# A two-layer network with experts: VectorE and ScalarE steps of the recurrence unit reordered, and other small moves up to the expert rounds

### What is the reference?

```python
def mixer_cd(h, w_in, conv_w, conv_b, gate_a_w, gate_a_b, gate_x_w, gate_x_b, lam, sconv_w, w_out):
    xc, yc, bd, cd, hd = split_cols(h @ w_in, CD_SIZES)
    xc = causal_dwconv(xc, conv_w, conv_b)
    xblk = xc.reshape(Bsz, T, LRU_BLOCKS, LRU_BW)
    r = jax.nn.sigmoid((jnp.einsum('btni,nij->btnj', xblk, gate_a_w).reshape(Bsz, T, LRU_WIDTH)
                        + gate_a_b).astype(jnp.float32))
    i = jax.nn.sigmoid((jnp.einsum('btni,nij->btnj', xblk, gate_x_w).reshape(Bsz, T, LRU_WIDTH)
                        + gate_x_b).astype(jnp.float32))
    log_a = -LRU_C * r * jax.nn.softplus(-lam.astype(jnp.float32))
    a = jnp.exp(log_a)
    b = jnp.sqrt(-jnp.expm1(2.0 * log_a)) * (i * xc.astype(jnp.float32))
    _, hs = lax.associative_scan(lru_combine, (a, b), axis=1)
    yc_out = hs.astype(h.dtype) * jax.nn.gelu(yc)
    yd_out = bd * causal_dwconv(cd * hd, sconv_w)
    return jnp.concatenate([yc_out, yd_out], axis=-1) @ w_out
...
def moe_swiglu(h, router_w, router_b, wg, wu, wd):
    logits = (h @ router_w).astype(jnp.float32) + router_b.astype(jnp.float32)
    top_val, top_idx = lax.top_k(logits, TOP_K)
    top_w = jax.nn.softmax(top_val, axis=-1)
    gates = jnp.sum(jax.nn.one_hot(top_idx, N_EXPERTS, dtype=jnp.float32) * top_w[..., None], axis=-2)
    for e in range(N_EXPERTS):
        out = out + gates[..., e:e + 1] * swiglu(h, wg[e], wu[e], wd[e])
    return out
```

### Which lines change?

In the recurrence unit VectorE does the convolution tiles before the weight splits of the next chunk, alternates scan pairs with weight splits, and sums two modulation slabs at another place. ScalarE takes the square root before the casts of chunk 6, and interleaves its casts of the scan's product. TensorE gets pairs of matmuls on constants whose result is not used, at three places, and two of the router's counting matmuls stand behind the signal that VectorE waits for. Ahead of the rounds VectorE splits the second half of the first tokens, which GpSimd did. In the rounds the modulation of the next tokens, eight tiles by VectorE at step 36, becomes one tile each by VectorE and ScalarE at steps 33 to 36, and the low half of the tokens is made at steps 38 and 39.

```diff
+            def stay_awake(bank, n):
+                for _ in range(n):
+                    pe.matmul(ps[:, bank, :], ident, consts[:, 0:512], start=True, stop=True)
             def turn_normed(u):
+                if u == 4:
+                    stay_awake(0, 2)
...
                     if (t, k) == (0, 4):
+                        stay_awake(7, 2)
                         turn_token(5, 1)
...
             mm.then_inc(sem("routed"), 1)
+            stay_awake(7, 2)
             pe.wait_ge(sem("vector2"), 4)
...
-            pe.matmul(ps[:, 1, 8:16], con("until"), mask[:, 1, :], start=False, stop=True)
-            pe.matmul(ps[:, 1, 16:24], ones, mask[:, 0, :], start=True, stop=False)
-            pe.matmul(ps[:, 1, 16:24], ones, mask[:, 1, :], start=False, stop=True).then_inc(sem("routed"), 1)
+            pe.matmul(ps[:, 1, 8:16], con("until"), mask[:, 1, :], start=False, stop=True).then_inc(sem("routed"), 1)
+            pe.matmul(ps[:, 7, 0:8], ones, mask[:, 0, :], start=True, stop=False)
+            pe.matmul(ps[:, 7, 0:8], ones, mask[:, 1, :], start=False, stop=True).then_inc(sem("routed"), 1)
...
 (ScalarE, recurrence unit)
+                elif c == 5:
+                    act.wait_ge(sem("vector2"), 3)
+                    f(A(LR, KT * S), A(LR, KT * S), ACT.Sqrt, sem("scalar2"))
+                    feed(after, 0, 3)
+                elif c == 6:
+                    for i in range(3):
+                        feed(after, i, i + 1)
+                        cd_high(i + 1, A(LH + 512 * i, 512), 2 * i)
                 else:
                     feed(after, 0, 3)
-                if c == 5:
-                    act.wait_ge(sem("vector2"), 3)
-                    f(A(LR, KT * S), A(LR, KT * S), ACT.Sqrt, sem("scalar2"))
...
 (ScalarE, rounds)
+            def modulated(n, k):
+                act.wait_ge(sem("gathered"), n)
+                nc.scalar.activation(A(EG, KT, P)[:, k, :], ps[:, 0, k * P:(k + 1) * P], ACT.Identity,
+                                     scale=shift[:, 1, k:k + 1], bias=shift[:, 1, KT + k:KT + k + 1])
+                    if 33 <= m < 37:
+                        modulated(i + 3, m - 33)
...
 (VectorE, recurrence unit)
-            slab_at = (7, 9, 9, 9, 12, 12, 12, 13)
+            slab_at = (7, 9, 9, 11, 13, 13, 13, 14)
+            def scan_pair(i):
+                L.settle()
+                for n in (2 * i, 2 * i + 1):
+                    L(V.tensor_tensor_scan(H[:, n, :], Aa[:, n, :], I_[:, n, :], 0.0, ALU.mult, ALU.add))
+                L.settle()
+                two = A(LH + 512 * i, 512)
+                tt(two, two, A(LY + 512 * i, 512), ALU.mult, sem("cd_product"))
...
+                elif c == 5:
                     dve.wait_ge(sem("scalar2"), 3)
                     L.settle()
                     tt(If, If, Rf, ALU.mult)
-                    for i in range(4):
-                        (the scan pair, as above)
+                    for i in range(3):
+                        scan_pair(i)
+                        feed(after, i, i + 1)
+                    feed(after, 3)
+                    cd_low(1, A(LH, 512), 0)
+                    feed(cd_out, 0, 1)
+                    scan_pair(3)
+                elif c == 6:
+                    for i in range(1, 4):
+                        feed(after, i, i + 1)
+                        cd_low(i + 1, A(LH + 512 * i, 512), 2 * i)
+                else:
+                    if c in (1, 2):
+                        for tile in range(4 * c - 4, 4 * c):
+                            conv_tile(tile)
                         L.settle()
+                        L(V.memset(small[:, 638:639], 0.0), sem("vector2"))
+                    feed(after)
...
+            feed(cd_out + 1, 0, 1)
             yd = B3[:, 8:12, :]
             conv(pad, yd, 3, "sconv_w_2", 4, 4)
+            feed(cd_out + 1, 1, 2)
             L.settle()
             tt(yd, yd, B3[:, 0:4, :], ALU.mult, sem("cd_product"))
-            feed(cd_out + 1)
-            for j in range(13, 16):
+            feed(cd_out + 1, 2)
+            for j in range(14, 16):
                 slab_add(5, j)
...
 (VectorE, ahead of the rounds and in them)
+            dve.wait_ge(sem("gathered_ready"), 2)
+            dve.wait_ge(sem("tokens_low"), 1)
+            V.tensor_copy(tokens_hl[:, 0, 4:8], gathered[:, 4:8]).then_inc(sem("tokens_high"), 1)
+            dve.wait_ge(sem("tokens_high"), 2)
+            V.tensor_tensor(tokens_hl[:, 1, 4:8], gathered[:, 4:8], tokens_hl[:, 0, 4:8].bitcast(F32), ALU.subtract
+                            ).then_inc(sem("tokens_low"), 1)
...
-                    if m == 36:
-                        modulate(i + 3, range(KT))
-                    if m == 38:
-                        gathered_low(i + 3)
+                    if 33 <= m < 37:
+                        ins = modulate(i + 3, (m - 29,))
+                        if m == 36:
+                            ins.then_inc(sem("gathered_ready"), 1)
+                    if m in (38, 39):
+                        gathered_low(i + 3, slice(4 * (m - 38), 4 * (m - 37)))
```

More of the change, by code:

```diff
@@ L642, in _ @@
                                                 ).then_inc(sem("kv_scaled"), 1)
[L644 to L650, removed]
+            four = slice(0, 4)
+            pool.wait_ge(sem("gathered_ready"), 1)
+            nc.gpsimd.tensor_copy(tokens_hl[:, 0, four], A(EG, KT, P)[:, four]).then_inc(sem("tokens_high"), 1)
+            pool.wait_ge(sem("tokens_high"), 1)
+            nc.gpsimd.tensor_tensor(tokens_hl[:, 1, four], A(EG, KT, P)[:, four], tokens_hl[:, 0, four].bitcast(F32),
+                                    ALU.subtract).then_inc(sem("tokens_low"), 1)
             pool.wait_ge(sem("vector2"), 6)
@@ L2213, in _ @@
                     lru_sigmoid("lru_x", range(4, 8))
+                elif c == 5:
[6 more added lines that the diff above has]
+                        cd_high(i + 1, A(LH + 512 * i, 512), 2 * i)
                 else:
                     feed(after, 0, 3)
-                if c == 5:
-                    act.wait_ge(sem("vector2"), 3)
-                    f(A(LR, KT * S), A(LR, KT * S), ACT.Sqrt, sem("scalar2"))
-                if c == 6:
-                    for i in range(2):
-                        cd_high(i + 1, A(LH + 512 * i, 512), 2 * i)
                 for j in range(2):
@@ L2238, in _ @@
                 feed(after, 3)
-            for i in range(2, 4):
-                cd_high(i + 1, A(LH + 512 * i, 512), 2 * i)
+            cd_high(4, A(LH + 1536, 512), 6)
             feed(cd_out + 1)
@@ L2286, in _ @@
                                        ).then_inc(sem("hidden_copied"), 1)
+                    if 33 <= m < 37:
+                        modulated(i + 3, m - 33)
                     if m == 37:
+                        act.wait_ge(sem("high_ready"), i * E_STEPS + (m + 1))
                         gathered_high(i + 3)
@@ L3113, in _ @@
                     tt(If, If, Rf, ALU.mult)
-                    for i in range(4):
-                        L.settle()
[L3116 to L3124, removed]
+                    for i in range(3):
+                        scan_pair(i)
+                        feed(after, i, i + 1)
+                    feed(after, 3)
+                    cd_low(1, A(LH, 512), 0)
[9 more added lines that the diff above has]
+                            conv_tile(tile)
+                        L.settle()
+                        L(V.memset(small[:, 638:639], 0.0), sem("vector2"))
+                    feed(after)
                 for j in range(slab_at[c], slab_at[c + 1]):
                     slab_add(5, j)
-            for i in range(2, 4):
-                cd_low(i + 1, A(LH + 512 * i, 512), 2 * i)
             dve.wait_ge(sem("cd_out1"), 14)
@@ L3161, in _ @@
                 L.settle()
-                tt(eq, lg, top[i].unsqueeze(2).broadcast_to([P, 2, 8]), ALU.is_equal)
-                L.settle()
-                tt(eq, eq, rank, ALU.mult)
+                for t in range(TT):
+                    stt(eq[:, t, :], lg[:, t, :], top[i][:, t:t + 1], con("eight_down"), ALU.is_equal, ALU.mult)
                 L.settle()
@@ L3183, in _ @@
                 ts(slot_of[:, :, r * EXPERTS:(r + 1) * EXPERTS], lg, -1.0 - P * r, ALU.add)
-            L(V.tensor_reduce(best[:, 0:1], ps[:, 1, 16:24], AX.X, ALU.max))
             L.settle()
@@ L3195, in _ @@
             build_selection(0).then_inc(sem("selected"), 1)
+            dve.wait_ge(sem("routed"), 3)
+            L(V.tensor_reduce(best[:, 0:1], ps[:, 7, 0:8], AX.X, ALU.max))
+            L.settle()
             ts(best[:, 1:2], best[:, 0:1], P + 0.5, ALU.is_gt, 1.0 * EXPERTS, ALU.mult)
@@ L3225, in modulate, with gathered_low @@
                                           shift[:, 1, k:k + 1], shift[:, 1, KT + k:KT + k + 1], ALU.mult, ALU.add)
-                ins.then_inc(sem("gathered_ready"), 1)
-            def gathered_low(n):
+                return ins
+            def gathered_low(n, four):
```

(11 more changed lines are left out.)

### What does the profiler show before the change?

The page is one execution under the profiler, slowest core; times in us unless marked ns, Lnnn a source line. Parts: engine busy times, 40 slices in busy tenths (PEclk is TensorE's granted clock), DMA queues, the critical chain, the costliest instruction groups (busy, mean ns, idle before and its releaser), DMA issues.

```text
span 2247.1 us, 30592 instructions
## 1 busy us (share of the span) xinstructions
PE 2146.3 (96%) x11791; PEld 1814.0 (81%) x11791; DVE 1740.4 (77%) x1712; ACT 1337.1 (60%) x1418; POOL 112.2 (5%) x141
## 2 busy tenths in 40 slices
PE   6999999999999999999988899999999999999995
PEld 5977897789888686998887688888888888888884
DVE  6466668777765665677868798889989989898996
ACT  4754445555434423443673677777777777777774
POOL 2000000000010010001000100000000000000000
PEclk8999999999999999999999899999999999999998
DMA  9754654457776302867744799999999999999994
GB/s 330 261 192 156 229 188 155 178 207 258 285 264 250 134 29 76 297 234 299 254 172 172 274 381 362 393 353 391 357 389 361 385 372 379 380 363 393 357 390 159
DMA packets 249440, 621.27 MB, mean 276 GB/s; under 512 B 13658, under 2 KB 22213, under 8 KB 249285
## 3 DMA queue, kind: packets, MB, share of 16 engines
q1 hardware_dynamic: 229444, 530.28, 64.6%
q0 software_dynamic: 16864, 81.86, 10.3%
q10 hardware_dynamic: 3042, 7.88, 0.9%
HBM read 611.60 MB, written 12.58 MB: 278 GB/s over the span
## 4 chain that ended last, share of the span: by engine, by line
PE 77%; DVE 13%; ACT 4%; DMA 2%; issue 2%; ACTq 0%; DVEq 0%; POOL 0%; POOLq 0%
PE ps L1556 24%; PE ps L720 14%; PE ps L1561 12%; PE ps L762 8%; PE ps L743 5%; DVE ada L2315 3%; DVE ring_low L2306 2%; ACT w_high L2273 2%; PE ps L818 2%; DVE arena L2315 2%; DVE arena L2306 1%; PE ps L1527 1%; DVE w_low L3263 1%; DVE arena L3224 1%; PE ps L1347 1%
## 5 line engine op out<-in xcount | busy, mean ns | idle before, releaser
L3263 DVE TENSOR_TENSOR w_low<-ring,w_high 128x2048 fp32r<-128x2048 f32 x288 | 656.0, 2292 | 85.4 <-PE ps L1561 65.5
L2273 ACT CAST w_high<-ring 128x2048 fp32r<-128x2048 f32 x288 | 548.1, 1909 | 194.0 <-PE ps L1561 177.8
L1605 ACT CAST part_high<-ring 128x1024 fp32r<-128x1024 f32 x287 | 297.3, 1048 | 308.9 <-PE ps L762 128.6
L2306 DVE TENSOR_TENSOR ring_low<-ring,part_high 128x1024 fp32r<-128x1024 f32 x287 | 340.9, 1218 | 153.3 <-ACT part_high L1605 151.5
L1556 PE MATMUL ps<-w_high,tokens_hl 128*128 128x512 f32 x1792 | 448.0, 392 | 1.8 <-POOL tokens_hl L649 1.7
L1556 PEld LDWEIGHTS ps<-w_high,tokens_hl 128*128 128x128 f32 x1792 | 333.3, 188 | 70.7 <-ACT w_high L2273 2.8
L762 PE MATMUL ps<-part_high,arena_split 128*128 128x512 f32 x752 | 238.8, 398 | 7.5 <-DVE arena_split L2306 3.3
L1561 PE MATMUL ps<-w_low,tokens_hl 128*128 128x512 f32 x896 | 240.8, 390 | 0.8 <-DVE w_low L3263 0.8
L1556 PE MATMUL ps<-w_high,hidden_hl 128*128 128x512 f32 x896 | 224.4, 393 | 0.0
L1561 PEld LDWEIGHTS ps<-w_low,tokens_hl 128*128 128x128 f32 x896 | 167.8, 188 | 37.9 <-DVE w_low L3263 2.6
L1556 PEld LDWEIGHTS ps<-w_high,hidden_hl 128*128 128x128 f32 x896 | 166.4, 188 | 34.2
(11 more groups left out here) (292 smaller groups left out, 2438.1 us busy)
## 6 DMA issues: line engine op xcount, KB each, us to landing
ring<-in_moe_w_gate SPq DMA_DIRECT2D x96, 1024.0 KB, 8.0
ring<-in_moe_w_up SPq DMA_DIRECT2D x96, 1024.0 KB, 8.1
ring<-in_moe_w_down SPq DMA_DIRECT2D x96, 1024.0 KB, 6.8
slab<-in_ada_w POOLq DMA_DIRECT2D x64, 768.0 KB, 5.4
ring<-in_w_in SPq DMA_DIRECT2D x22, 2048.0 KB, 8.0
ring<-in_w_ff SPq DMA_DIRECT2D x16, 2048.0 KB, 8.7
hT<-in_moe_w_up SPq DMA_DIRECT2D x16, 1024.0 KB, 7.9
hT<-in_moe_w_gate SPq DMA_DIRECT2D x16, 1024.0 KB, 8.7
```

Of the source, the lines that this page charges most:

```text
L1605: L(nc.scalar.copy(o, i), s)
L2273: nc.scalar.copy(high, whole).then_inc(sem("high_ready"), 1)
L2306: L(V.tensor_tensor(o, a, b, op), s)
L3263: V.tensor_tensor(low, whole, high.bitcast(F32), ALU.subtract).then_inc(sem("low_ready"), 1)
```

### What were the times without the change?

| | |
|---|---|
| median of three runs | 2248.99 us (2243.76 to 2251.31) |
| profiled execution | 2248.96 us, span 2247.1 us |
| TensorE matmuls busy | 2146.3 us (96%) |
| VectorE busy | 1740.4 us (77%) |
| ScalarE busy | 1337.1 us (60%) |
| GpSimd busy | 112.2 us (5%) |
| mean granted TensorE clock | 0.981 |

### Faster or slower?

New time over old: 0.9899, so faster.

The changed kernel took 2227.49 us (median of four, 2221.97 to 2231.10) against 2246.70 us for the kernel before (median of four); the ratio is 0.9899, with a 95% interval of 0.9879 to 0.9919. (The ratio is not the quotient of these two medians, which is 0.9914; by the ratio the gain is 22.7 us.)

What follows compares the result with a forecast made beforehand. The prediction took TensorE, busy 96% of the span, as the bound, so only its stops could give time. Terms 2 + 1.5 + 5.2 + 1 + 2 + 1.5 = 13.2 us off 2248.99 us gave 2236 us, between 2229 and 2244 us.

Steps and rivals of the forecast that it cites:

- the rounds: Expert rounds: spreading the modulation over four steps and two engines wins at most 2.6 us; 1.5 us taken.
- The recurrence unit: Unit where most of TensorE's idle time lies; its terms were 2, 1.5, 5.2, 1 and 2 us.
- The convolution ahead of the weight splits: Before the first gate product's second half: product starts 3.5 us earlier, new wait in the chunk before; 2 us kept.
- the clock behind it (1.5 us): Gate product matmuls after the first stop: a shorter stop keeps the clock, about 1.5 us more.
- The scan pairs alternated with splits: Recurrence unit's second stop: splits no longer wait for the last scan; both waits, 5.2 us, should go.
- the clock (1 us): Behind the second stop's two waits: about 1 us of half clock should go with them.
- The shorter end of the unit: End of the recurrence unit: one modulation slab fewer and its shorter waits give an estimated 2 us.
- strongest way to slower: Splits behind convolutions starve TensorE over 3.5 us in two chunks, router work delays the first round; about 2256 us.
- The router and the first tokens: Router's stage, counted as nothing: constant matmuls keep the clock, but VectorE splits half the tokens before its first expert weights.

### Why was the prediction wrong?

**The main cause is the rounds, and their term was mis-sized: 1.5 us forecast, about 10 us measured.** The step that failed is the bound. The forecast put the most that spreading the modulation could win at the 2.6 us of waits that the profile listed for TensorE in the rounds, and took 1.5 us. With the rounds' edits alone the kernel took 2238.67 us, 0.9957 of before, about 9.7 us less, and the period of each of the eight rounds fell from 120.30 to 119.04 us. The changed kernel with its rounds put back kept only 0.9957, and its period was 120.30 us again. The list was the wrong row to take: it holds one gap of 0.39 us a round, while three matmul steps lasted 2.91, 3.10 and 3.40 us instead of 2.72 us. The ends of matmuls are modelled in the profile, and two of the three stops do not show as idle time. The starts of the steps, or the distance of one instruction from itself a round later, would have given 1.25 us a round.

**What in the rounds did it.** VectorE, which splits the weights for TensorE, was 2.05 us ahead of it. It modulated the eight tiles of the next tokens in one piece of 2.64 us, which used that lead up; ScalarE stood 2.97 us behind the piece and cast its weights late; and two low halves of the tokens, 1.29 us in one piece, followed ahead of the step that lost most (0.68 us). With the eight tiles cut to two a step, the low halves to one a step, and all left on VectorE, the period was also 119.04 us, although VectorE still waited 0.81 us for ScalarE. So spreading the work did it, and not the share that ScalarE took. How much each of the two pieces cost is not shown.

**The recurrence unit was over-sized: 11.7 us forecast (2 + 1.5 + 5.2 + 1 + 2), 5.4 us measured.** With the new order of the unit alone the kernel took 2242.23 us, 0.9976 of before (an interval of 2.5 to 8.5 us). In that kernel's trace the unit takes 134.4 us from its first product to its end, against 140.6 us before, so 6.2 us, and the terms come out as follows.

- *The convolution ahead of the weight splits (2 us) and the clock behind it (1.5 us):* 2.8 us instead of 3.5. The wait of 5.76 us ahead of the gate products went, and the forecast wait in the chunk before came, with 3.55 us, so the net of 2 us was right. The clock was over-sized: it fell in the shorter stop too, and the three groups of eight matmuls behind it took 1.43, 1.91 and 1.68 us (granted clock 0.61), against 1.11 us at full clock.
- *The scan pairs alternated with splits (5.2 us) and the clock (1 us):* nearly right, with 5.5 us. From the fifth chunk of weights to the unit's output product 3.7 us were won, with one wait of 1.33 us left, and the first chunk of the output product ran 1.8 us faster (11.1 instead of 12.9 us), at a granted clock of 1.00 instead of 0.87.
- *The shorter end of the unit, 2 us:* wrong in sign, and no measured number stood behind this term. From the end of that chunk to the turn of the modulation (TensorE's transposes of its sums) the changed kernel took 15.8 us, the one before 13.1 us; 0.6 us of this came back up to the end of the unit. The second weight split of the next chunk now stands behind the whole short convolution, so TensorE waits 3.05 us and restarts slowly. The forecast named this danger, splits behind a convolution, as its strongest way to slower, but did not look for it at this place.

The changed kernel's own trace shows less, 4.8 us from the unit's first product to its end: its first sixteen matmuls there ran at a granted clock of 0.51 and cost 1.5 us. The other four traces with the new order do not show this.

**The router and the first tokens were counted as nothing and gave something.** The changed kernel with its rounds put back took 2236.75 us, a gain of 9.7 us, and the unit alone gave 5.4 us. This leaves about 4 us, with wide intervals; nine of the ten times with the unit alone lie above all four of the other kernel. The rest includes a pair of constant matmuls ahead of the unit and small moves in the router that no run takes alone.

From the end of the unit to the fourth step of the rounds the kernel before took 34.9 us, and the changed kernel with the old rounds 31.7 us. The changed kernel itself took 34.9 us, in an execution whose gather (the 32 matmuls that collect the first round's tokens) took 6.67 us at a granted clock of 0.55. Where the gather ran so slowly with the old router, as it did with the rounds alone changed, the stretch took 43.0 us. There GpSimd's cast of the second half of the tokens fell beside VectorE's subtractions, took 7.01 instead of 0.61 us, and held TensorE up for 5.1 us. In the one slow gather with the new split of the tokens, by VectorE, no such wait stood. The forecast's reason, that the constant matmuls keep the clock, held in one execution and not in another: from the last pair to the gather the granted clock was 1.00 in the changed kernel with the old rounds and 0.60 in the changed kernel. The average worth of the new split, and that of the constant matmuls, stay open: with the second half of the tokens split on GpSimd again the kernel took 0.9917 of before, without the constant matmuls 0.9921, and both intervals hold the 0.9899 of the changed kernel.

**The sum.** The errors ran against each other: about 6 us too much in the unit, 8.5 us too little in the rounds, and some 4 us ahead of the rounds that were counted as nothing. That the sum of 2236 us came within 9 us of the measured 2227.49 us is in part luck. The range of 2229 to 2244 us was built on the listed waits; a bound of 2.6 us for the rounds left no room for their 10 us.

### What carries over to other kernels?

In a loop, take the cost of stops from the period of one instruction from round to round, or from the starts of its steps, not from the listed idle times: here the list gave 0.39 us of 1.25 us a round, and over eight rounds the 1.25 us make 10 us. Work of a feeding engine that fits in the average of a loop can still cost time when it comes in one piece; cut it into pieces shorter than the engine's lead over the one it feeds (here the lead was 2.05 us; the piece of 2.64 us cost time, and pieces of 0.72 us, one a step, cost none). When feeds and other work of an engine are put in a new order, look at every place where a feed now stands behind the work: of three places here where it stood behind a convolution, two became waits of over 3 us.

### What did the runs show of the hardware?

A GpSimd cast of 128x512 numbers took 0.61 us alone and 7.01 us when VectorE's three subtractions of 128x2048 numbers (two SBUF inputs each, 6.68 us in all) ran beside it; it ended only behind them. The page "GPSIMD Engine Reference" of the Trainium skill says in its section "Specifications" that GpSimd's SBUF interfaces are shared with VectorE, with contention against VectorE instructions that have two SBUF inputs. The trace agrees. The hold-up went the other way too: in the kernel before, where GpSimd's subtraction of 128x512 numbers (3.22 us, against 1.27 us ahead of them) ran beside the first two of VectorE's three, these took 2.61 and 3.38 us instead of 2.28 us.

The clock was not the same in each execution of the same instructions. With the constant matmuls, the stretch from the last pair to the gather had a granted clock of 1.00 in the changed kernel with the old rounds and of 0.60 in the changed kernel; the gather took 5.43 us (granted clock 0.69) and 6.67 us (0.55). So a pair of matmuls in a wait did not always hold the higher of the two levels, 2.4 GHz; in the changed kernel nearly the whole gather ran at the lower one, 1.2 GHz.
